# GpSimd makes each low part of the weights in four instructions of 512 columns instead of one of 2048

### Which function is being tuned?

```python
def first_block(x, ...):
    h = x @ w_in + b_in                       # conv, gated linear attention and gate inputs
    y_conv = conv_module(conv_a, conv_g, ...) # 31-tap causal conv, layer norm, silu, @ w_co
    y_gla = gla_branch(q, k, v, r, f_lr, ...) # chunked linear attention, @ w_gla_out
    merged = sigmoid(gate_a) * y_conv + sigmoid(gate_b) * y_gla
    x = layer_norm(ALPHA * x + merged @ w_out + b_out)
    return layer_norm(ALPHA * x + hier_moe(x, ...))   # 64 experts, 2 per token

def second_block(x, p, ...):
    h = rmsnorm(x) @ w_in
    ya = (rg_lru(causal_conv(lru_x)) * gelu(lru_gate)) @ w_lru_br
    yb = dsa_attention(q, k, v, qi, ki, wi, rel_bias) @ w_attn_br  # top 64 keys
    x = x + (sigmoid(gate_a) * ya + sigmoid(gate_b) * yb) @ w_out
    up = rmsnorm(x) @ w_up                                # 2 x 3072 columns
    x = x + (gelu(causal_conv3(up[:, :3072])) * up[:, 3072:]) @ w_down
    return x + sigmoid(rmsnorm(x) @ w_ple_gate) * (p @ w_ple_proj)
```

### What was edited?

The one subtraction of GpSimd for a half of a unit becomes four, each of a quarter of it: 512 adjoining columns where the unit is laid out by rows, or two of the eight row blocks with 256 columns each. Only the last of the four adds to the semaphore. The order of the subtractions and what they wait for stay the same.

```diff
+LOW_PIECES = 4
...
+            def piece(x, q):
+
+                if len(x.shape) == 2:
+                    n = x.shape[1] // LOW_PIECES
+                    return x[:, n * q:n * q + n]
+                n = DC // LOW_PIECES
+                return x[:, n * q:n * q + n, :]
+
             def weights_low(part, *names):
 
                 for name in names:
                     for h, (w, high) in enumerate(halves(part, name)):
                         pool.wait_ge(S("high_ready"), split_count(part, name) + h + 1)
-                        g.tensor_tensor(r32(w), w, r32(high), ALU.subtract).then_inc(S("low_ready"), 1)
+                        for q in range(LOW_PIECES):
+                            w_q, high_q = (piece(x, q) for x in (w, high))
+                            ins = g.tensor_tensor(r32(w_q), w_q, r32(high_q), ALU.subtract)
+                        ins.then_inc(S("low_ready"), 1)
```

### What does the profiler show before the change?

One profiled execution on the slowest core, in us unless ns is written; L12 is line 12 of the kernel. 1 busy time (PEld: TensorE's weight loads), 2 busy tenths in 40 slices (PEclk: granted clock), 3 DMA queues, 4 the chain that ended last, 5 costly groups with the idle time before them and its releaser, 6 DMA issues.

```text
span 1864.4 us, 21403 instructions
## 1 busy us (share of the span) xinstructions
PE 1432.7 (77%) x9194; PEld 986.5 (53%) x9194; DVE 560.3 (30%) x874; ACT 451.2 (24%) x554; POOL 566.4 (30%) x151
## 2 busy tenths in 40 slices
PE   6998887865766567656775667564999689899897
PEld 6898886521332133312331233121899678899785
DVE  1997366000000000000000000002658942257602
ACT  3354531100000000000000000002347353534433
POOL 6786363000000000000000000002384738687782
PEclk9999999988998898889988898888799899899998
DMA  8453338899999999999999999999155333445450
GB/s 325 153 182 136 124 136 315 324 409 410 410 410 410 410 410 410 409 410 410 410 410 410 410 410 410 410 409 393 52 181 204 136 113 136 141 183 185 169 180 23
DMA packets 116576, 539.42 MB, mean 289 GB/s; under 512 B 4440, under 2 KB 8544, under 8 KB 108832
## 3 DMA queue, kind: packets, MB, share of 16 engines
q1 hardware_dynamic: 113232, 532.44, 73.1%
q0 software_dynamic: 1184, 3.94, 0.6%
q10 hardware_dynamic: 2096, 2.11, 0.4%
HBM read 537.41 MB, written 1.06 MB: 289 GB/s over the span
## 4 chain that ended last, share of the span: by engine, by line
DMA 40%; PE 32%; DVE 11%; SPq 7%; ACT 5%; issue 3%; POOL 2%; DVEq 0%; ACTq 0%
DMA ring<-in_w 39%; PE bank L547 26%; SPq L381 7%; PE bank L766 4%; DVE slab L1423 2%; POOL ring_parts L485 2%; ACT ring_parts L1008 2%; DVE slab L1427 1%; DMA ring<-in_units 1%; DVE slab L1508 1%; DVE rows_parts L1755 1%; DVE slab L1849 0%; DVE slab L1486 0%; PE bank L752 0%; DVE slab L1517 0%
## 5 line engine op out<-in xcount | busy, mean ns | idle before, releaser
L485 POOL TENSOR_TENSOR ring_parts<-ring,ring_parts 128x2048 fp32r<-128x2048 f32 x114 | 547.6, 4829 | 259.3 <-ACT ring_parts L1008 259.3
L766 PE MATMUL bank<-ring,slab 128*32 128x512 f32 x2016 | 335.5, 801 | 304.6 <-DMA ring<-in_w 303.7
L547 PE MATMUL bank<-slab_parts,ring_parts 128*128 128x256 f32 x3328 | 506.1, 288 | 27.5 <-DVE slab_parts L1438 14.2
L547 PEld LDWEIGHTS bank<-slab_parts,ring_parts 128*128 128x128 f32 x3328 | 464.9, 196 | 33.6 <-DVE slab_parts L1438 14.8
L766 PEld LDWEIGHTS bank<-ring,slab 128*32 128x32 f32 x2016 | 65.7, 133 | 563.4 <-DMA ring<-in_w 389.9
L499 POOL TENSOR_TENSOR slab_parts<-slab,slab_parts 128x1088 fp32r<-128x1088 f32 x1 | 2.5, 2494 | 946.9 <-ACT slab_parts L1157 946.9
L1008 ACT ACTIVATE ring_parts<-ring 128x2048 fp32r<-128x2048 f32 x114 | 211.6, 1908 | 114.3 <-PE bank L547 114.3
L1689 DVE TENSOR_TENSOR slab<-slab,bank 128x512 f32<-128x512 f32 x16 | 11.0, 687 | 624.4 <-PE bank L766 624.4
L547 PE MATMUL bank<-rows_parts,ring_parts 128*128 128x256 f32 x752 | 188.1, 287 | 0.0
L547 PE MATMUL bank<-ring_parts,slab_parts 128*128 128x512 f32 (+1 forms) x672 | 166.2, 398 | 15.2 <-POOL ring_parts L485 6.5
L547 PEld LDWEIGHTS bank<-ring_parts,slab_parts 128*128 128x128 f32 x672 | 129.8, 196 | 44.4 <-POOL ring_parts L485 8.2
(11 more groups left out here) (290 smaller groups left out, 916.1 us busy)
## 6 DMA issues: line engine op xcount, KB each, us to landing
ring<-in_w SPq DMA_DIRECT2D x190, 2048.0 KB, 23.7
ring<-in_units SPq DMA_DIRECT2D x59, 2048.0 KB, 8.0
slab<-in_w SPq DMA_DIRECT2D x2, 2048.0 KB, 14.9
ring<-in_units SPq DMA_DIRECT2D x2, 1024.0 KB, 14.1
slab<-bias_scratch ACTq DMA_DIRECT2D x2, 1024.0 KB, 8.0
slab<-in_xT SPq DMA_DIRECT2D x1, 1024.0 KB, 5.2
rows<-in_ln_g POOLq DMA_DIRECT2D x2, 512.0 KB, 8.8
slab<-in_x SPq DMA_DIRECT2D x1, 1024.0 KB, 4.9
```

The costliest lines, as they stand in the source:

```text
L485: g.tensor_tensor(r32(w), w, r32(high), ALU.subtract).then_inc(S("low_ready"), 1)
L547: return mm(out_, l, r, start=start and first, stop=stop and last)
L766: last = mm(b[CAP * j:CAP * j + CAP, :], xg[:, c, CAP * j:CAP * j + CAP], wt[:, j, i, :], start=c == 0, stop=c == DC - 1, tile_position=(0 ...
```

### How long did it take before?

| | |
|---|---|
| median of 3 runs | 1871.41 us (1871.27 to 1871.55) |
| profiled execution | 1866.17 us, span 1864.4 us |
| TensorE matmul busy | 1432.7 us (77%) |
| VectorE busy | 560.3 us (30%) |
| ScalarE busy | 451.2 us (24%) |
| GpSimd busy | 566.4 us (30%) |
| share of the chain that ended last | DMA 40%, PE 32%, DVE 11%, POOL 2% |

### What did the forecast say?

Outside the expert stage, mostly busy TensorE waits at joints for VectorE chains or first low parts. From 1871.4 us, less 6 and 9 at two joints, plus 4, 3 and 1 of costs: 1864.4 us, range 1853 to 1877.

### What happened to the run time?

The kernel now needs 1.1% less time.

The kernel with four pieces takes 1852.02 us (median of 4 runs, 1847.93 to 1854.15); in the same comparison the kernel before takes 1871.48 us. The ratio is 0.989, with a 95% interval of 0.9869 to 0.9912. By the medians that is about 19.5 us less, by the ratio 20.6. The spans of the profiled executions, 1864.4 and 1846.2 us, are 18.2 us apart.

What follows compares the result with a forecast made beforehand.

Steps and rivals of the forecast that it cites:

- The price of a piece: GpSimd's subtractions: about 0.15 us does not grow with columns, so four pieces take some 0.45 us more than one.
- The gain at the two joints: Ahead of the gated attention's and recurrent branch's outputs, VectorE's waits shrink by about 3.2 us each: 6 and 9 us gained.
- The other hold-up at the first joint: Ahead of the gated attention's output, a wait in a row of small instructions, one of two making 6 us.
- the second joint: Ahead of the recurrent branch's output: three waits (multiply, scan, multiply) shrink, 9 us gained, TensorE standing still behind them.
- the third: Costs set against the gains: 4 us on the chain, 3 us in the feed-forward, 1 us in the convolution's norm.
- Feed-forward, 3 us lost forecast: At the feed-forward's end, where TensorE is full: shorter, more frequent turns hold GpSimd up oftener, 3 us lost.
- The picture of turns: Beside many small VectorE instructions, engines take turns; pieces make turns shorter and more, and VectorE's whole series ends as late.
- Norm of the convolution, 1 us lost forecast: In the convolution's norm: VectorE's series ends as late and GpSimd is held up oftener, 1 us lost.
- Chain, 4 us forecast: GpSimd holds 2% of the chain, about eight subtractions, each dearer in pieces: 4 us more.
- The way to the slower side: Feed-forward: pieces cost 0.4 us, GpSimd exceeds TensorE's 11.5 us per unit, twelve units lose 1.5 each; about 1882 us; slower: 0.20.

Runs made afterwards that it cites:

- twelve units: Yg1, gc1, gc3, gb1, gb3, yc1, yc3, ya1, ya3, gd1 and the down projection's first two in four pieces, others whole: 1860.17 us, ratio 0.9941 against the kernel before.

### Why was the prediction too small?

**The main cause, stated outright.** VectorE instructions that need what GpSimd's subtraction also uses wait until the running subtraction ends. In pieces that wait is 1.1 us instead of 4.3. It pays only where TensorE has nothing left but what VectorE is making. With 14 of the 57 units left whole, those beside such places, and the other 43 in pieces, the kernel took 1875.8 us against 1870.2 us for the kernel before: without the 14 nothing is left of the gain of 19.5 us. (The 14 alone in pieces were not run, so it is not shown that they bring all of it.) Three of them in pieces alone gave 9 us (1858.0 against 1867.0). And with nothing divided, but GpSimd held back until one 128x2048 multiply was done, that multiply fell from 6.59 to 2.29 us and TensorE's next products began 5.7 us earlier.

The Trainium skill ("SBUF — State Buffer", section "Who interferes with whom") says that a VectorE instruction with two inputs in SBUF contends with a GpSimd instruction that reads SBUF, that the one that comes second is blocked until the first is through, and that one input outside the two-port modes does not contend. The trace agrees: 6.59 us against 2.29 us for the multiply of two tiles, and 6.55 us both times for the reciprocal of one.

**The price of a piece: right in size, by luck.** Estimated was 0.45 us more per half unit. Measured is 0.4 us by the spacing (10.0 us instead of 9.2 for a unit) and 0.5 us by the shortest durations (four times 1252 ns against 4506 ns). But the working was wrong. It took 0.15 us that does not grow with the columns from 4829 ns for 2048 columns and 2494 ns for 1088. These two give 2.43 ns per column and a rest of minus 0.15 us. The 4829 ns are an average that holds subtractions held up by VectorE; with the shortest, 4506 ns, the rest is plus 0.2 us.

**The gain at the two joints: right in size, partly by luck.** 6 us were forecast ahead of the gated attention's output (two hold-ups less) and 9 us ahead of the recurrent branch's (three). The shift is how much earlier one and the same matmul starts than in the kernel before, in us, negative for earlier. It went from -2.2 at the products of the convolution's output to -8.2 at those of the gated attention's output, 6.0 us, and from -5.7 at 1436 us to -14.9 behind the logits, 9.2 us. The hold-ups of the three multiplies and the scan shrank by 3.2 to 3.4 us each, as forecast. Three things were not as forecast.

- *The other hold-up at the first joint*, in a row of eight small instructions, went away whole, 4.4 us (7.63 to 3.26 us), because GpSimd now starts as the row ends. With that unit whole and the 43 others in pieces the row was as free (3.26 us). The joint could not give more than the 6.6 us that TensorE had stood there, and that stand is gone.
- *At the second joint* TensorE's long stand was not at the recurrent branch's output (4.5 us in two parts) but at the attention's logits, 9.8 us: VectorE scales their inputs behind the recurrence. All of these 14.3 us are gone.
- *A new stand of 7.1 us* came in their place. VectorE now gets in between the pieces, so the four pieces of one half unit took 13.2 us beside the multiply, the scan and the multiply, and TensorE waited for that low part. The 9.2 us are thus 7.2 us less standing and 2.0 us from a higher granted clock over the same matmuls.

**The step that failed is the third: 8 us of costs.** These were 4 us for eight dearer subtractions on the chain, 3 us at the end of the feed-forward and 1 us in the convolution's norm. The 4 us came. The 3 us and the 1 us did not: both places gained, and the hold-ups in the softmax, which gained too, were left at nothing. Outside the two joints the profiled kernel did not lose 8 us but gained 3 (18.2 less 15.2); in the second profile of the same kernel it was 3.5.

- *Feed-forward, 3 us lost forecast, 3.9 gained: the largest miss.* The shift went from -14.9 at 1609 us of the kernel before to -18.8 behind the start of the down projection. The picture of turns was right: the causal convolutions (three taps in the feed-forward, four in the recurrence) held VectorE for 49.6 and 64.2 us in two groups before (L1423, L1427), and 32.6 and 82.2 us after, 113.8 and 114.8 in sum. The wrong step was from there to the end: TensorE had full work meanwhile, and until the down projection it stood for GpSimd only 1.0 us before and 0.5 us after. At the down projection a stand of 4.3 us for a low part is gone, and one of 2.2 us, for an earlier low part, has come. The granted clock fell behind either stand; behind the one of the kernel before the next 10 us held 31 matmuls at 0.70, where the kernel after runs the same products at 1.00 and 45 in 10 us (2.9 us, -15.9 to -18.8). The stretches, first that of the kernel before, then two of the kernel after: behind its own stand of 2.2 us, and over the same products:

```profile
1766.00:1776.00 10.00, 9.97 (x31) 7.98 (x32) 0.00 (x0) 0.40 (x1) 9.01 (x2) 0.70 0.01 2
```

```profile
1734.00:1744.00 10.00, 7.80 (x28) 5.93 (x27) 7.59 (x6) 5.61 (x4) 8.16 (x7) 0.83 0.31 131
...
1750.00:1760.00 10.00, 9.93 (x45) 8.20 (x45) 0.00 (x0) 3.17 (x2) 10.00 (x10) 1.00 0.46 154
```

- *Norm of the convolution, 1 us lost forecast.* Eight multiplies of 128x256 beside a unit of subtractions took 11.57 us before and 10.43 us after: a gain of 1.1. In turns with pieces VectorE is through after its eighth, not only after the second whole subtraction.
- *Chain, 4 us forecast: right in size.* Four of TensorE's stands grew by 4.1 us together: from 2.2 to 4.2 and from 1.0 to 1.6 us in the last mix stage of the first block, and from 2.2 to 2.8 and from 0.8 to 1.6 us around the output projection of the second. Part of it is not dearer subtractions but turns: in the mix stage GpSimd, now slower, is still at work when VectorE's small instructions come, and two of them met a piece each (1.64 and 1.75 us instead of 0.69) before TensorE could go on. In the shift the 2.6 us of the mix stage show as 0.9, since the clock there did not fall as it had behind the old stand of 6.6 us (1.6 us). The new stand of 7.1 us comes on top. The stand of 9.8 us ahead of the logits took up most of it, but not all: VectorE had the logits' inputs ready at 1473.5 us, and TensorE, without a further stand, came to them at 1475.7. About 2 us of the gain were lost so, by this estimate.

**What was not counted.** In the softmax a negation of 128x8 numbers took 3.15 us before and 0.17 us after; with the rest of that stretch TensorE gained 2.1 us more (-14.9 to -17.0).

The way to the slower side, GpSimd falling behind TensorE in the feed-forward, did not come true. A unit took 10.3 to 11.5 us there, turns included, and TensorE needs 11.5. It was close, and in finer pieces it may well come true; that wasn't tried.

**What stays open.** The clock. In the profiles of all five experimental kernels, TensorE's granted clock fell to its lower level at the router and gave back about 4 us; in both profiles of the whole change, and in that of the kernel before, it stayed at 1.00 there. Whether this belongs to the kernels or comes and goes isn't settled: the kernel before alone ran from 1864.8 to 1875.9 us in 19 runs on one chip. So the parts (9 and 7 us, or 10 us for twelve units) can't be added to the whole more closely than some 4 us.

How much hangs on it shows when TensorE's time outside the expert stage is parted into stands and time spent running the same matmuls (worked out from the traces; us against the kernel before):

| in pieces | stands | running |
|---|---|---|
| all 57 units, first and second profile | -12.8, -14.3 | -4.6, -0.1 |
| the three units beside the joints | -12.8 | +4.8 |
| all but these three | -11.5 | +6.6 |
| none, GpSimd held back once | -7.8 | +5.2 |
| twelve units | -11.2 | +6.1 |
| the 43 others | -2.4 | +9.7 |

In stands, three units alone bring nearly as much as all 57. Most of what the whole change has over them in these profiles is time at the higher clock. The two columns are not independent, as slower matmuls hide some stands. So the hold-ups at the joints are shown as the cause of the first 9 or 10 us; for the rest, smaller hold-ups and the clock are not told apart.

### What carries over to other kernels?

Look for a VectorE instruction whose duration is its own time plus one whole GpSimd instruction, and ask whether another engine then waits for it; a duration is not always work. If so, cut the GpSimd instruction that runs beside it, or hold it back until VectorE is through. Elsewhere cutting brought nothing: 0.13 us more for each further piece, and no gain from 43 units. The cut also lets VectorE in between the pieces, so ask who waits for the last of them: here one half unit took 13.2 us and TensorE stood 7.1 us for it. And a cost found on the chain is to be followed on to the next wait of the same engine. That wait takes up the cost as far as it reaches, but a change may take the wait away too.

### What did the runs show of the hardware that was not expected?

- VectorE and GpSimd take strict turns when both have instructions ready: in the kernel after, eight VectorE multiplies of 0.42 us beside the eight pieces of a unit ran at one per 1.4 us, one piece between each two. The other side pays too: a piece of 1.30 us beside a 2.3 us multiply took 3.35 us, and one beside the scan 5.38 us.
- The hold-up does not depend on size: an instruction on 128x8 numbers took 3.15 us instead of 0.17, as it waited for what was left of the subtraction. It has one input only, like the reciprocal that was never held up; so the kind of instruction counts, not only the number of inputs.
- A stand of TensorE can cost more than itself: after the 4.3 us stand at the down projection the granted clock averaged 0.70 in the next 10 us. After the 2.2 us stand of the kernel after it averaged 0.83 over the 10 us around it, while with all but three units in pieces it stayed at 1.00 behind a stand as long at the same place. So a stand is not always followed by such a fall.
